# Layer 0's key and value projections of the memory in split float32r

**Trace summary.** One profiled execution on the slowest core, in us unless ns is written; L12 is line 12 of the kernel. 1 busy time (PEld: TensorE's weight loads), 2 busy tenths in 40 slices (PEclk: granted clock), 3 DMA queues, 4 the chain that ended last, 5 costly groups with the idle time before them and its releaser, 6 DMA issues.

```text
span 1101.2 us, 15773 instructions
## 1 busy us (share of the span) xinstructions
PE 1010.6 (92%) x6306; PEld 688.6 (63%) x6306; DVE 283.6 (26%) x655; ACT 338.7 (31%) x598; POOL 306.0 (28%) x293
## 2 busy tenths in 40 slices
PE   6999997998989999998599999899898999899995
PEld 4987964787755555554299775479765555455452
DVE  3251434213361111111110133321336111012112
ACT  5645313445511111110255533454551111011012
POOL 3866532753310000000168500175330000000000
PEclk9999999899989999999899999999998999999998
DMA  9982633232639999999955532432264999799840
GB/s 342 394 242 77 229 94 130 102 135 76 251 146 426 423 424 425 425 425 415 393 188 166 190 104 77 152 114 117 77 258 168 424 425 424 309 426 423 348 184 39
DMA packets 54676, 280.44 MB, mean 255 GB/s; under 512 B 2472, under 2 KB 3504, under 8 KB 38064
## 3 DMA queue, kind: packets, MB, share of 16 engines
q1 hardware_dynamic: 53088, 276.55, 64.1%
q10 hardware_dynamic: 1488, 2.48, 0.6%
HBM read 275.62 MB, written 1.06 MB: 251 GB/s over the span
## 4 chain that ended last, share of the span: by engine, by line
PE 79%; DVE 6%; DMA 5%; ACT 4%; SPq 3%; issue 1%; POOL 0%; DVEq 0%; ACTq 0%
PE ps L1438 22%; PE ps L1699 19%; PE ps L1725 10%; PE ps L1454 5%; PE ps L1459 4%; PE ps L1733 4%; DMA ring<-in_moe_w 4%; SPq L491 2%; PE ps L1410 1%; PE ps L1644 1%; PE ps L1486 1%; PE ps L1504 1%; PE ps L1631 1%; PE ps L1683 1%; SPq L521 1%
## 5 line engine op out<-in xcount | busy, mean ns | idle before, releaser
L652 POOL TENSOR_TENSOR arena_r<-ring,arena_r 128x512 fp32r<-128x512 f32 x112 | 145.5, 1310 | 200.6 <-ACT arena_r L702 194.6
L1699 PE MATMUL ps<-ring,arena 128*64 128x256 f32 x1536 | 176.9, 383 | 3.8 <-DMA ring<-in_moe_w 3.5
L1699 PEld LDWEIGHTS ps<-ring,arena 128*64 128x64 f32 x1536 | 109.3, 138 | 74.8 <-issue 25.8
L615 POOL COPY arena<-arena 128x256 f32 x64 | 24.0, 403 | 422.5 <-PE ps L1699 313.4
L652 POOL TENSOR_TENSOR vmem_r<-ring,kmem_r 128x512 fp32r<-128x512 f32 x80 | 106.5, 1347 | 89.7 <-ACT kmem_r L702 85.4
L1725 PE MATMUL ps<-ring,xs 128*64 128x512 f32 x384 | 89.0, 606 | 13.5 <-DMA ring<-in_moe_w 11.2
L702 ACT ACTIVATE arena_r<-ring 128x512 fp32r<-128x512 f32 x112 | 68.7, 630 | 67.2 <-PE ps L1438 67.2
L920 ACT ACTIVATE xs<-ps 128x256 f32<-128x256 f32 x32 | 12.3, 384 | 244.9 <-PE ps L1699 244.8
L1438 PE MATMUL ps<-arena_r,hT_r 128*128 128x512 f32 x256 | 71.9, 401 | 1.8 <-issue 1.8
L1316 DVE COPY xs<-ps 128x256 f32<-128x256 f32 x32 | 13.6, 425 | 223.7 <-PE ps L1712 223.7
L702 ACT ACTIVATE kmem_r<-ring 128x512 fp32r<-128x512 f32 x80 | 49.3, 629 | 57.6 <-PE ps L1438 57.3
(11 more groups left out here) (295 smaller groups left out, 1414.1 us busy)
## 6 DMA issues: line engine op xcount, KB each, us to landing
ring<-in_moe_w SPq DMA_DIRECT2D x66, 2048.0 KB, 17.3
spare<-in_moe_w SPq DMA_DIRECT2D x10, 2048.0 KB, 14.9
arena<-in_moe_w SPq DMA_DIRECT2D x10, 2048.0 KB, 19.4
extra<-in_moe_w SPq DMA_DIRECT2D x10, 2048.0 KB, 21.8
ring<-in_xa_wkv SPq DMA_DIRECT2D x8, 2048.0 KB, 10.9
ring<-in_even_w_in SPq DMA_DIRECT2D x6, 2048.0 KB, 20.7
ring<-in_odd_w_qkv SPq DMA_DIRECT2D x6, 2048.0 KB, 22.4
ring<-in_xa_wq SPq DMA_DIRECT2D x4, 2048.0 KB, 9.2
```

The lines of the kernel that those rows point to most:

```text
L615: g_.tensor_copy(hsel[:, k, (e % 2) * CAP:(e % 2 + 1) * CAP], hd[:, k, bass.ds(at, CAP)]).then_inc(hsel_ready, 1)
L652: g_.tensor_tensor(lo, ring[:, slot(L, u), k * 512:(k + 1) * 512], hi.bitcast(F32), ALU.subtract).then_inc(piece_lo, 1)
L1699: ins = t.matmul(bank(to)[64 * c:64 * c + 64, r * S:(r + 1) * S], tokens[:, k, :], w[:, k, c, :], start=(k == 0), stop=(k == KD - 1))
```

**Timings so far.**

| | before |
| --- | --- |
| median of 3 runs | 1102.15 us (1102.01 to 1104.16) |
| the profiled execution: its time, its span in the trace | 1102.98 us, 1101.2 us |
| TensorE matmuls busy | 1010.6 us (92%) |
| ScalarE, GpSimd, VectorE busy | 338.7, 306.0, 283.6 us |
| share of TensorE in the chain that ended last | 79% |

**Reference program.**

```python
def memory_cross_attention(h, mem_n, wq, wkv, wo):
    B, S, _ = h.shape
    M = mem_n.shape[1]
    q = (h @ wq).reshape(B, S, XA_HEADS, XA_HEAD_DIM)
    k, v = jnp.split(mem_n @ wkv, 2, axis=-1)
    ...
    s = jnp.einsum('bshd,bmhd->bhsm', q, k).astype(jnp.float32) * (XA_HEAD_DIM ** -0.5)
    p = jax.nn.softmax(s, axis=-1)
    o = jnp.einsum('bhsm,bmhd->bshd', p.astype(v.dtype), v).reshape(B, S, D_MODEL)
    return o @ wo

def reference(x, mem, ...):
    mem_n = rms_norm(mem, mem_norm_g)
    for i in range(DEPTH):
        h = rms_norm(x, norm_mix_g[i])
        y = hgrn_conv_mixer(h, ...) if i % 2 == 0 else diff_attention(h, ...)
        x = x + y
        x = x + memory_cross_attention(rms_norm(x, norm_xattn_g[i]), mem_n, xa_wq[i], xa_wkv[i], xa_wo[i])
        x = x + hierarchical_moe(rms_norm(x, norm_ffn_g[i]), ...)
    return rms_norm(x, final_norm_g)
```

**Modification.** Layer 0's units 6 to 9 go through the same three products a block. The memory is split in place once, the high part by ScalarE into `extra` and the low part by VectorE over `memT`; GpSimd adds the two together again for layer 1, where the memory units stay as they were. ScalarE makes the weights' high pieces, GpSimd the low pieces of even blocks and VectorE those of odd blocks. The pieces have their own four buffers, the high ones over `hT`, so they can begin when unit 5 is done.

```diff
+        memory_pieces = in_place_of("hT", 0, [PIECES, 512]), in_place_of("extra", 2048, [PIECES, 512])
+        memThi, memTlo = in_place_of("extra", 0, [KD, M]), in_place_of("memT", 0, [KD, M])
...
-        SPLIT = [u for u in range(PROJ) if not 6 <= u < 10]
+        SPLIT = [(L, u) for L in range(DEPTH) for u in range(PROJ) if L == 0 or not 6 <= u < 10]
         T_MIX, T_OUT, T_XA, T_XO = range(4)
         def split_at(L, u):
-            return L * len(SPLIT) + SPLIT.index(u)
+            return SPLIT.index((L, u))
+        def of_memory(L, u):
+            return L == 0 and 6 <= u < 10
+        def by_dve(L, u, k):
+            return of_memory(L, u) and k % 2 == 1
+        LO_POOL = [(L, u, k) for L, u in SPLIT for k in range(KD) if not by_dve(L, u, k)]
+        def wait_lo(eng, L, u, k):
+            if by_dve(L, u, k):
+                eng.wait_ge(memory_lo, ((u - 6) * KD + k) // 2 + 1)
+            else:
+                eng.wait_ge(piece_lo, LO_POOL.index((L, u, k)) + 1)
         def piece(L, u, k):
-            hi, lo = pieces[u < 6 and (L, u) not in ((0, 0), (0, 1))]
+            if of_memory(L, u):
+                hi, lo = memory_pieces
+            else:
+                hi, lo = pieces[u < 6 and (L, u) not in ((0, 0), (0, 1))]
             return split_at(L, u) * KD + k, hi[:, k % PIECES, :], lo[:, k % PIECES, :]
         def wait_piece_used(eng, L, u, k):
@@ -451,11 +471,13 @@
             n, k = split_at(L, u), k - PIECES
             if k < 0:
                 n, k = n - 1, k + KD
-            if n < 0:
+            if n < 0 or ((L, u) == (0, 10) and k >= KD - PIECES):
                 return
+            if (L, u) == (0, 6) and k >= KD - PIECES:
+                k = KD - 1
             if k == KD - 1:
-                L_, i_ = divmod(n, len(SPLIT))
-                eng.wait_ge(proj_done, L_ * PROJ + SPLIT[i_] + 1)
+                L_, u_ = SPLIT[n]
+                eng.wait_ge(proj_done, L_ * PROJ + u_ + 1)
             else:
                 eng.wait_ge(piece_used, n * (KD - 1) + k + 1)
...
+                sp.wait_ge(memory_whole, 1)
                 load_w2(L, 2)
...
+            def low_pieces(L, u, ks):
+                for k in ks:
+                    n, hi, lo = piece(L, u, k)
+                    pool.wait_ge(piece_hi, n + 1)
+                    g_.tensor_tensor(lo, ring[:, slot(L, u), k * 512:(k + 1) * 512], hi.bitcast(F32),
+                                     ALU.subtract).then_inc(piece_lo, 1)
+            def whole_memory():
+                pool.wait_ge(proj_done, 10)
+                for i in range(4):
+                    ins = g_.tensor_tensor(memT[:, 2 * i:2 * i + 2, :], memTlo[:, 2 * i:2 * i + 2, :].bitcast(F32),
+                                           memThi[:, 2 * i:2 * i + 2, :].bitcast(F32), ALU.add)
+                ins.then_inc(memory_whole, 1)
             for L in range(DEPTH):
-                for u in SPLIT:
-                    for k in range(KD):
-                        n, hi, lo = piece(L, u, k)
-                        pool.wait_ge(piece_hi, n + 1)
-                        g_.tensor_tensor(lo, ring[:, slot(L, u), k * 512:(k + 1) * 512], hi.bitcast(F32),
-                                         ALU.subtract).then_inc(piece_lo, 1)
+                for u in range(PROJ):
+                    if not 6 <= u < 10:
+                        low_pieces(L, u, range(KD))
+                    if (L, u) == (0, 13):
+                        whole_memory()
                     if (L, u) == (0, 5):
                         for lev in range(1, LEVELS + 2):
                             args(lev)
                             if lev > 1:
                                 weigh_k(lev - 1)
+                                at = KD // 2 * (lev % 2)
+                                low_pieces(0, 6 + (lev - 2) // 2, (at, at + 2))
                         weigh_k(LEVELS + 1)
+                        low_pieces(0, 9, (4, 6))
                 tokens(L)
...
+                act.wait_ge(hT_dve, 4)
+                for i in range(4):
+                    own.inc(s.activation(memThi[:, 2 * i:2 * i + 2, :], memT[:, 2 * i:2 * i + 2, :], ACT.Copy),
+                            memory_hi_split)
                 split(0, 5, 1)
                 level_exp(1)
                 level_exp(2)
+                split(0, 6, 0)
                 read_unit(0, 5, gh[:, :, :], ACT.Sigmoid)
                 level_exp(3)
+                split(0, 6, 1)
+                level_exp(4)
+                split(0, 7, 0)
                 read_unit_T(0, 6, kmem[:, 0:4, :])
-                level_exp(4)
                 level_exp(5)
+                split(0, 7, 1)
+                level_exp(6)
+                split(0, 8, 0)
                 read_unit_T(0, 7, kmem[:, 4:8, :])
-                level_exp(6)
                 level_exp(7)
+                split(0, 8, 1)
+                level_exp(8)
+                split(0, 9, 0)
                 read_unit(0, 8, vmem[:, :, 0:512])
-                level_exp(8)
+                split(0, 9, 1)
...
+                    dve.wait_ge(memory_hi_split, i + 1)
+                    own.inc(v.tensor_tensor(memTlo[:, 2 * i:2 * i + 2, :], memT[:, 2 * i:2 * i + 2, :],
+                                            memThi[:, 2 * i:2 * i + 2, :].bitcast(F32), ALU.subtract), memory_split)
+                def low_pieces(half):
+                    u = 6 + half // 2
+                    for k in (4 * (half % 2) + 1, 4 * (half % 2) + 3):
+                        n, hi, lo = piece(0, u, k)
+                        dve.wait_ge(piece_hi, n + 1)
+                        own.inc(v.tensor_tensor(lo, ring[:, slot(0, u), k * 512:(k + 1) * 512], hi.bitcast(F32),
+                                                ALU.subtract), memory_lo)
                 mul(1)
+                low_pieces(0)
                 for lev in range(3, LEVELS + 2):
                     take(lev - 3)
                     mul(lev - 1)
+                    low_pieces(lev - 2)
                 take(LEVELS - 1)
                 mul(LEVELS + 1)
                 dve.wait_ge(cross_done, 1)
                 step(v.tensor_copy(crossT[:, :, :], bank(4).rearrange("p (n t) -> p n t", t=P)), cross_read)
                 take(LEVELS)
+                low_pieces(7)
...
-            def split_unit(L, u, t_, transposed, first=False):
+            def split_unit(L, u, t_, transposed, first=False, ks=range(KD), h_hi=hThi, h_lo=None):
                 pj = L * PROJ + u
                 if pj >= 2:
                     wait_read(pe, *divmod(pj - 2, PROJ))
                 dst = pair(pj)
-                h_lo = turn_lo(L, t_)
-                for k in range(KD):
+                if h_lo is None:
+                    h_lo = turn_lo(L, t_)
+                for k in ks:
                     n, w_hi, w_lo = piece(L, u, k)
                     if first and k % 2 == 0:
                         pe.wait_ge(lo_ready, 4 * (4 * L + t_) + k // 2 + 1)
-                    pe.wait_ge(piece_lo, n + 1)
-                    for i, (w, h) in enumerate(((w_hi, hThi), (w_hi, h_lo), (w_lo, hThi))):
+                    pe.wait_ge(piece_hi, n + 1)
+                    wait_lo(pe, L, u, k)
+                    for i, (w, h) in enumerate(((w_hi, h_hi), (w_hi, h_lo), (w_lo, h_hi))):
...
+                def memory_half(half):
+                    split_unit(0, 6 + half // 2, None, half < 4, ks=range(4 * (half % 2), 4 * (half % 2) + 4),
+                               h_hi=memThi, h_lo=memTlo)
...
+                pe.wait_ge(memory_split, 4)
                 for half in range(7):
-                    unit(0, 6 + half // 2, memT, half < 4, part=half % 2)
+                    memory_half(half)
                     if half < 6:
                         level(half + 1)
                 level(LEVELS + 1)
...
-                unit(0, 9, memT, False, part=1)
+                memory_half(7)
...
+                        if j == 0:
+                            pe.wait_ge(memory_whole, 1)
                         unit(1, 6 + j // 2, memT, j < 4, part=i)
...
```

More of the change, by code:

```diff
@@ L326, in build @@
             more_turned more_turns_read more_out more_out_read more_done more_step base_ready hi_split lo_split
-            dense_ready gathered hd_act hd_dve hd_pad tail_zero u_ready shifted_in taps_done""".split()
+            dense_ready gathered hd_act hd_dve hd_pad memory_lo memory_hi_split memory_split memory_whole tail_zero u_ready shifted_in taps_done""".split()
         (x_in, mem_in, small_in, mixc_in, early_in, t5_stored, t5_in, fgain_in, out_done, piece_hi, piece_lo,
@@ L339, in build @@
          more_done, more_step, base_ready, hi_split, lo_split, dense_ready, gathered, hd_act, hd_dve,
-         hd_pad, tail_zero, u_ready, shifted_in, taps_done) = (sem(n) for n in names)
+         hd_pad, memory_lo, memory_hi_split, memory_split, memory_whole, tail_zero, u_ready, shifted_in, taps_done) = (sem(n) for n in names)
         MORE_STEPS = 2
@@ L1495, in mixer0 @@
                     split_unit(0, u, T_MIX, True)
```

(1 more changed line is left out.)

**Outcome.** Run time stayed within half a per cent, up by 0.3%.

| | before | after |
| --- | --- | --- |
| median of 13 runs each | 1103.31 us | 1106.83 us (1103.42 to 1109.35) |
| ratio after to before | | 1.003, 95% interval 1.0021 to 1.004 |
| span of the profiled execution | 1101.2 us | 1104.7 us |
| TensorE matmuls busy | 1010.6 us | 1005.1 us |
| ScalarE, GpSimd, VectorE busy | 338.7, 306.0, 283.6 us | 356.9, 344.5, 320.3 us |

The kernel became 0.3% slower, 3.5 us by the medians, though TensorE has 5.5 us less to do. Lines differ in number: L1510 is what L1438 was, L1558 was L1486, L1550 was L1478, L675 was L652, L743 was L702, L611 and L613 were L588 and L590, L626 was L603, L1139 and L1140 were L1086 and L1087, L1126 was L1073. L1183 is new: VectorE's low pieces.)

The account below looks back on a forecast made before the run. TensorE was taken to bound the kernel from unit 5 to the end of the mixer's level loop. Removing 8.7 us less a 5.5 us later start gave 3.2 us less, 1102.15 to 1099.0 us, between 1096.9 and 1102.0.

Parts of the forecast that it names:

- What a half costs TensorE: Layer 0's memory units: half a unit falls from 6.91 or 6.87 us to 5.70 or 5.57; seven count, 8.7 us removed.
- The start of the loop, 5.5 us later: Before the first memory half: ScalarE's four memory-splitting copies delay unit 5's second half and GpSimd; start 117.4 instead of 111.92 us.
- VectorE's odd pieces would arrive in time: First memory half: VectorE's low pieces of odd blocks are ready beside the delayed start, with no added time.
- After that I expect no waits: Loop after its start: arguments, exponential, first high piece and two low pieces take some 6.4 us, under TensorE's about 7.5.
- The other side: Before the first half: TensorE's 3 us pause lowers its clock for a half, costing 5.7 us, kernel 1104.7; slower given 0.06.
- The eighth half off the chain: End of the level loop: the last half does not count, as the chain leaves TensorE for ScalarE at 179.23 us.
- the memory's rebuilding in the slack of the cross-attention: First cross-attention: GpSimd's rebuilding of the memory falls into its slack; no separate size given.
- the shift of the expert weights' loads: Expert layers: the weights' loads shift along with TensorE; no separate size given.

Follow-up runs that it names:

- the four variants: Edits of the changed kernel: VectorE's low pieces cut, 1100.87 us; memory's rounding earlier, 1105.07; all low pieces on VectorE, 1107.87; cut and rounding earlier, 1102.09.

**Why the prediction was wrong.**

The main cause of the slowdown against the forecast is that VectorE and GpSimd hold each other up. With VectorE's low pieces reduced to 8 of 512 columns from the second memory half on, and nothing else changed, the kernel took 1100.87 us instead of 1106.83, and the stretch from the first memory half to level eight (the last step but one of the score computation) 50.5 us instead of 55.5. GpSimd's low pieces fell from 1.65 to 1.45 us with it, though nothing of GpSimd's was edited.

- **What a half costs TensorE: right.** The forecast took 5.70 and 5.57 us instead of 6.91 and 6.87 from projections that were split already. Where nothing waited, with VectorE's pieces cut, halves took 5.71 and 5.55 us, and the whole loop 50.5 us against 50.2 forecast.
- **The start of the loop, 5.5 us later: right, in its path too.** From the start of unit 4 the first memory half began 5.4 us later. As forecast, the path runs through the memory's rounding (2.07 us of copies), the last high and low pieces of unit 5, GpSimd's arguments for two levels, the exponential and the first pieces of the new kind. That VectorE's odd pieces would arrive in time missed by a little: TensorE waited 0.58 us for one inside the first half. The rounding made TensorE wait 2.75 us in unit 5 (0.34 before). Behind that wait the granted clock was 0.72 over 108 to 112 us and unit 5's second half took 7.2 us instead of 5.7, but GpSimd's arguments took longer still and hid it: with VectorE's pieces cut, the clock stayed at 1.00 behind the same wait, and the first memory half began no earlier (31.2 us from the start of unit 4, against 30.9). Putting the rounding earlier gained 1.9 us there and 1.8 us in the kernel.
- **"After that I expect no waits": this step failed.** It added GpSimd's and ScalarE's operations in a row to 6.4 us, at the durations that they had while VectorE was mostly idle, and gave VectorE no share in that row. In the loop a half needs on GpSimd two arguments of 1.04 us, a weighing of 1.27 and two low pieces of 1.26, together 5.9 us; on VectorE, with both inputs in SBUF, the sum of scores 1.23, the query weighing 0.69 and two low pieces of 0.65, together 3.2 us. Each fits beside TensorE's 7.5 us; both in a row make 9.1. The period measured was 8.1 us: the operations run nearly one after the other. Both engines were busy for 49.2 of 50 us, against 19.0 and 16.1 before. With 5.3 us of waits and slower feeding, the stretch took 55.5 us where 50.2 were forecast; 1.5 us of it is one wait before level eight, whose weighed queries VectorE delivered late. Moving all low pieces to VectorE did not help (1107.87 us, a period of 8.5 us), because they then collide with GpSimd's arguments and weighing: four of them took 5.33 us there and 2.50 where GpSimd was idle.
- **The other side.** The forecast named the lower clock after the first pause, 5.7 us, as the way to be slower. It did not come there in the changed kernel. But in the stretch from level eight to the reading of the result the clock was 0.81 and 0.76 over 176 to 184 us, where it had been 1.00; the small products took 4.6 us instead of 2.9, and the stretch 1.9 us more, which the forecast had at nothing. It was 1.3 to 1.9 us longer in the four variants as well, each with a lower clock there. That points to the change, but there is one profile of each kernel and no run isolated it, so its cause stays open.
- **The rest.** The eighth half off the chain, the memory's rebuilding in the slack of the cross-attention and the shift of the expert weights' loads held: the chain of waits shows no GpSimd operation and no new wait for a load behind the mixer.

The sum is then 5.4 - 3.5 + 1.9 - 0.6 = 3.2 us more at 182 us, and 3.5 us more at the end, instead of 3.2 us less. That the two agree so well is in part luck: the changed kernel was 1.9 us behind at 219 us and 4.3 us behind at 268 us, as the lower clock fell on different stages of the two profiles.

The rule on this is in the Trainium skill, "SBUF — State Buffer", section "Who interferes with whom": GpSimd's only port pair is VectorE's second one, and it is an exclusive lock; a VectorE instruction with two SBUF inputs contends with a GpSimd instruction that reads SBUF, one with at most one SBUF input outside its two-port modes does not. The traces agree on both halves: a two-input operation stretched from 0.81 to 1.66 us, while the one that reads PSUM and SBUF stayed at 1.21 us; and the 8-column operation that needs 0.12 us alone took up to 1.2 us beside GpSimd's low pieces.

**What to carry to other kernels.**

Before handing a job to VectorE and GpSimd "together", add up the two-input SBUF operations of both engines for the stretch as if one engine had to do them all, and compare that sum with what the bounding engine needs. Count also how many operations meet, and not only their lengths: one cut to 8 of 512 columns still took up to 1.2 us, as it waited for its neighbour's. And price work placed ahead of a tight chain by what waits for it; here four short copies, 2.1 us together, moved the start of the loop by about their length, and moving them out of the way gained 1.9 us, while the clock that fell in TensorE's pause behind them cost nothing, because GpSimd's path was longer.

**What the runs showed of the hardware.**

- An operation of 8 columns cost up to ten times its own length beside a busy GpSimd (1.2 against 0.12 us), and GpSimd's low pieces beside it took 1.48 us (2.96 us for two) instead of 1.26.
- Two of GpSimd's low pieces and two of VectorE's, issued side by side, took 3.41 and 3.34 us, and 3.97 us from the start of the first (131.08 us) to the end of the last (135.05 us). One by one they take 3.8 us (2 x 1.26 + 2 x 0.65), so sharing them between the engines gained nothing.
- The granted clock after a pause of TensorE varied between profiles. Behind the same wait of 2.75 us in unit 5 it stayed at 1.00 with VectorE's pieces cut and was 0.72 in the changed kernel. The products of the layer's cross-attention (32 of them) took 7.17 us before and in two of the variants and about 9.1 us after and in the two others, behind the same pause of 0.69 us; 64 matmuls of the expert layers near 940 us took 8.83 us before, after and in two variants and 7.15 us in the two others. No run shows why, so a single profile can be off by 1.7 to 1.9 us at each such place, and the medians of the runs, not the spans of two profiles, carry the verdict.
